# Turning h1 with a transposing DMA instead of TensorE transposes

### What does this kernel compute?

```python
h = rmsnorm(x, norm1_g)                       # h1, 1024 wide
q, k, v, g, bg, cg, xt = split(h @ w_in)      # 7 blocks of 512 columns
o_ret = silu(g) * groupnorm(retention(rotary(q), rotary(k), v))
o_conv = bg * conv3(cg * xt)
x = x + concat([o_ret, o_conv]) @ w_out
h2 = rmsnorm(x, norm2_g)
x = x + (silu(h2 @ w_gate) * (h2 @ w_up)) @ w_down
y = rmsnorm(x, norm_f_g)
```

### What does the change do?

Step P is empty on every engine. In step Y SyncE, once hb0 is written, issues one transposing DMA from hb0 straight into the tile's columns of h1T (or h1s), and then the loads that it issued before. VectorE may write hb0 again, and TensorE may use the tile, when that DMA has landed (h1_in). From group 2 on SyncE also waits until the last convolution matmul that reads the old h1T is done.

```diff
@@ _count
-        elif st == "P":
-            tp["x", T[k]] = len(tp)
+        def h1_in_place(e, t):
+            e.wait_ge(h1_in, 16 * (XO[t] + 1))
@@ tensor_program
-                if stage == "P":
-                    pe.wait_ge(hb0_done, XO[T[k]] + 1)
-                    turn(("x", T[k]), 8, lambda a: hb0[:, a * 128:(a + 1) * 128])
-                elif stage == "Z":
+                if stage == "Z":
@@ Q
-                    turned_out(pe, ("x", t))
+                    h1_in_place(pe, t)
@@ G
-                    turned_out(pe, ("x", T[-1]))
+                    h1_in_place(pe, T[-1])
@@ scalar_program
-                elif stage == "P":
-                    t = T[k]
-                    turned(act, ("x", t))
-                    act.activation(out=h1(g)[:, :, cols(t)], in_=pT[:, :, :], func=AF.Copy).then_inc(pt_free, 1)
@@ vector_program, Y
                     if i:
-                        turned(dve, ("x", BY_X[i - 1]))
+                        h1_in_place(dve, BY_X[i - 1])
@@ sync_program, Y
                     i = XO[T[k]]
+                    if 2 <= g < 4:
+                        filled(sp, last_conv(g - 2))
                     sp.wait_ge(hb0_done, i + 1)
+                    sp.dma_start_transpose(out=h1(g)[:, :, cols(T[k])], in_=hb0[:, :]).then_inc(h1_in, 16)
                     if i < 2 or 5 <= i < NT - 2:
                         load_x(i + 5 if i < 2 else i + 2)
```

More of the change, by code:

```diff
@@ L354, in build_program @@
         rf_in = [sem("rf_in%d" % i) for i in range(2)]
-        h2T_in, sc_in = sem("h2T_in"), sem("sc_in")
+        h2T_in, sc_in, h1_in = sem("h2T_in"), sem("sc_in"), sem("h1_in")
         x2_out = [sem("x2_out%d" % i) for i in range(2)]
```

### Where does the old version spend its time?

How to read it: one execution, slowest core, us unless ns; L and a number is a source line. 1 busy time by engine, 2 the same in 40 slices (tenths; PEclk the granted TensorE clock), 3 DMA queues, 4 the chain that set the end, 5 groups by cost and what they waited for, 6 DMA issues and landing times.

```text
span 942.4 us, 14011 instructions; the slowest of 8 cores (929.7 to 942.4 us)
## 1 busy us (share of the span) xinstructions
PE 845.2 (90%) x4740; PEld 439.5 (47%) x4740; DVE 345.6 (37%) x665; ACT 241.1 (26%) x463; POOL 164.4 (17%) x270
## 2 busy tenths in 40 slices
PE   0799779687996789999799999999999999999996
PEld 0355445244453445544344444444466456546652
DVE  1443747364555635764221123211322132113212
ACT  3145244332344304532221012110111011102110
POOL 2641125240453312510100010000100000000000
PEclk9899989798998979999899999999999999999999
DMA  9999106999399951798699104001120030003001
GB/s 226 226 183 174 37 23 114 177 184 174 90 175 201 128 124 48 217 273 205 180 223 214 54 22 156 1 1 34 73 84 1 35 134 1 35 23 112 1 1 67
DMA packets 82376, 104.41 MB, mean 111 GB/s; under 512 B 3522, under 2 KB 66370, under 8 KB 82308
## 3 DMA queue, kind: packets, MB, share of 16 engines
q1 hardware_dynamic: 54068, 63.41, 23.0%
q0 software_dynamic: 23344, 26.74, 21.7%
q10 hardware_dynamic: 4896, 13.37, 3.8%
HBM read 103.44 MB, written 38.34 MB: 150 GB/s over the span
## 4 chain that ended last, share of the span: by engine, by line
PE 72%; DMA 20%; DVE 4%; issue 2%; ACT 0%; POOL 0%; SPq 0%; DVEq 0%; POOLq 0%; ACTq 0%
PE pb L432 50%; PE pb L593 17%; DMA rets<-Rf 6%; DMA Rf<-sret 5%; DMA x_s<-xr 3%; DMA w_in<-w_in 2%; PE pT L449 2%; DMA xin<-x 1%; PE pb L546 1%; DMA h2T<-h_s 1%; DVE oT L752 1%; DVE Ccp L761 0%; DVE hb L908 0%; DMA xr<-x 0%; PE pb L440 0%
## 5 line engine op out<-in xcount | busy, mean ns | idle before, releaser
L432 PE MATMUL pb<-h2T,gu 128*128 128x384 bf16 (+1 forms) x1760 | 325.3, 347 | 1.7 <-DMA h2T<-h_s 1.7
L432 PEld LDWEIGHTS pb<-h2T,gu 128*128 128x128 bf16 x1760 | 172.1, 98 | 153.1 <-issue 2.2
L593 PE MATMUL pb<-wdn,aT 128*128 128x512 bf16 x748 | 162.3, 379 | 0.0
L914 DVE TENSOR_TENSOR aT<-pb,sgg 128x384 bf16<-128x384 f32 (+1 forms) x110 | 67.2, 611 | 237.6 <-PE pb L432 232.5
L715 ACT ACTIVATE sgg<-pb 128x384 bf16<-128x384 f32 (+1 forms) x110 | 58.6, 533 | 262.2 <-PE pb L432 261.6
L432 PE MATMUL pb<-h1T,w_in 128*128 128x512 bf16 x512 | 125.6, 396 | 0.1
L593 PEld LDWEIGHTS pb<-wdn,aT 128*128 128x128 bf16 x748 | 73.1, 98 | 88.0
L948 POOL TENSOR_SCALAR ms<-ss 128x1 f32<-128x1 f32 x51 | 12.7, 248 | 571.1 <-ACT junk L606 569.7
L432 PE MATMUL pb<-w_in,h1T 128*128 128x512 bf16 x384 | 97.5, 406 | 4.4 <-DMA w_in<-w_in 4.4
L606 ACT ACTIVATE junk<-xr 128x1024 bf16<-128x1024 f32 x36 | 38.1, 1059 | 178.0 <-DVE xr L921 153.1
L432 PEld LDWEIGHTS pb<-h1T,w_in 128*128 128x128 bf16 x512 | 50.2, 102 | 56.7 <-issue 10.0
(11 more groups left out here) (99 smaller groups left out, 613.2 us busy)
## 6 DMA issues: line engine op xcount, KB each, us to landing
xr<-x SPq DMA_DIRECT2D x19, 512.0 KB, 14.6
x_s<-xr ACTq DMA_DIRECT2D x17, 512.0 KB, 10.0
xr<-x_s SPq DMA_DIRECT2D x17, 512.0 KB, 5.5
y<-xr SPq DMA_DIRECT2D x17, 512.0 KB, 2.6
xin<-x SPq DMA_DIRECT2D x14, 512.0 KB, 7.5
w_in<-w_in POOLq DMA_DIRECT2D x7, 1024.0 KB, 32.1
gate_s<-w_gate POOLq DMA_DIRECT2D x4, 1408.0 KB, 24.4
up_s<-w_up POOLq DMA_DIRECT2D x4, 1408.0 KB, 29.3
```

The source lines that it names most:

```text
L432: ins = pe.matmul(bk[:, 0:N], lhsT=lhsT, rhs=rhs, start=(i == 0), stop=(i == len(chunks) - 1))
L593: ins = pe.matmul(bk[:, :], lhsT=aT[:, fc, s * 128:(s + 1) * 128], rhs=wdn[:, fc, half * 512:(half + 1) * 512], start=(fc == 0), stop=(fc ...
L914: dve.tensor_tensor(out=aT[:, fc, 0:N], in0=bk[:, 0:N], in1=sgg[fc % 2][:, 0:N], op=ALU.mult).then_inc(free_sem(("f", g, fc, 1)), 1)
```

### How fast was the old version?

| what | value |
|---|---|
| time, median of 3 runs | 944.31 us (943.94 to 944.6) |
| profiled execution | 943.93 us, span of its slowest core 942.4 us |
| PE (TensorE matmul) busy | 845.2 us, 90% |
| DVE (VectorE), ACT (ScalarE), POOL (GpSimd) busy | 37%, 26%, 17% |
| 0 to 40 us | PE busy 14.75 us, DMA share 0.99 |
| 160 to 200 us | PE busy 31.63 us, DMA share 1.02 |
| chain that ended last, by engine | PE 72%, DMA 20%, DVE 4%, issue 2% |

### Did it help?

Slower: a run takes 4.3% more time than it did.

The changed kernel takes 984.55 us (median; 981.83 to 986.37) beside 944.12 us for the kernel before: ratio 1.0429, 95% interval 1.0401 to 1.0457, 40 us slower. In some executions of these kernels the cores of one die ran at a lower clock and the time was longer; the times and ratios here leave those out.

What follows compares the result with a forecast made beforehand. In the first 425 us TensorE's in-order stream and DMA chains it waits in were taken to bound the kernel by turns. A 20 us slip less 8 and 3 us gave 9 to 11 us slower: 954 us, range 936 to 988.

Steps and rivals of the forecast that it cites:

- the size of the transfers: Five transposing DMAs at the start: first landing at 28 us, 6 to 7 us for each following, fifth near 60 us.
- the waiting in turn: Single buffer hb0 at the start: five round trips follow each other, so TensorE's stream slips by about 20 us.
- The slack at the start: TensorE at the start: 4.4 us of slack where it takes up h1s, ready at 36.2 us before.
- 8 us of transposes: TensorE after the start: removed transposes of hb take some 8 us off its time.
- 3 us of waits: TensorE's 15.4 us of waits for VectorE's rows: 3 us more credited as gain.
- The way to the other side: Transposing transfers landing within 3 us in the crowded start: nothing slips, about 935 us; chance of faster 0.25.

### Why the prediction had the direction right and the size wrong

Predicted were 954 us, measured 984.55 us: slower, as forecast, but by 40 us and not by 10.

**Main cause.** At the start five tiles of h1 are turned one after another through a single row buffer, each by a DMA of 256 KB that runs beside the weight loads. They took 22.8, 12.4, 13.2, 13.4 and 10.8 us; with VectorE's writes between them the fifth tile was ready at 94.4 us, where TensorE's turn had it at 36.2 us, and TensorE's stream stood 52 us behind. Turning those five tiles with TensorE again, and only them, removed the whole loss: 936.8 us, 0.9928 of the kernel before.

**The step that failed: the size of the transfers.** The prediction put the first landing at 28 us and each further transfer at 6 to 7 us, so that the fifth lands near 60 us. The first landed at 38.9 us (11 us later), and the four others took 12.4 us in the mean, together about 24 us more: that is the 34 us between 60 and 94.4. The 6 to 7 us came from a row with 8.5 us for ScalarE's stores of the same 256 KB, but those were in runs of 2 KB, and between 130 and 425 us, where the weight queue held 34% of the DMA engines. At the start that queue held 95.6% in the third transfer, and the new transfer writes 1,024 runs of 256 bytes. A plain copy in 2 KB runs at the start took 7.2 to 7.6 us, which is about what was predicted; one in 256-byte runs took 12.5 to 13.3 us, the same as the transposing one. So an equal number of bytes was taken for an equal transfer, and the number of pieces and the neighbours were left out.

**What makes them slow: the weight loads.** With six weight loads held back until the five tiles were turned, the last three transfers landed in 3.1 us each, and the kernel took 960.2 us. With five row buffers, so that nothing waits for a landing, the tiles still came about 10 us apart and the kernel took 968 to 977 us: the waiting in turn, which the prediction had as the mechanism, is real but the smaller part, about 14 of the 58 us by which the fifth tile was late. From ScalarE's queue, without the x loads ahead, the transfers took 6.7 to 18.1 us and the kernel 987.9 us; the one of 6.7 us ran while the weight queue held 48.0% of the DMA engines, the one after it, of 14.8 us, while it held 91.6%. For the first transfer the cause stays open: weight loads and SyncE's own first loads ran beside it in every run (1.72 and 2.67 MB in the changed kernel), and it took 18 to 25 us. The Trainium skill ("DMA: Bandwidth & Descriptors", Queues, rings and completion order) says that a DMA engine takes its queues in turn, packet by packet. The traces show that both queues advance together, but neither packets nor bytes in a fixed proportion: in the third transfer 1,854 packets of weights (1.87 MB) passed with 1,108 of SyncE's queue (0.44 MB), and beside a copy in 2 KB runs 977 (0.99 MB) with 213 (0.54 MB).

**The slack at the start.** The prediction let 4.4 us of TensorE's wait for weights absorb some of the delay. With the fifth tile 58 us late, TensorE's stream slipped by 52 us (a step reached at 68.6 us before is reached at 120.7 us), so some 6 us were absorbed, near what was put.

**The gain was right in sum, in part by luck.** Predicted were 8 us of transposes and 3 us of waits. From that step to the feed-forward part the changed kernel is 11.6 us shorter. TensorE's transposes of hb took 18.7 us there before and 10.8 us after, so the 8 us came as predicted. The 3 us of waits did not: TensorE is idle for 60.9 us there before and 60.6 us after. The 15.4 us for VectorE's rows of h1 are gone, but 31.3 us of waits for the residual x rows stand where there were none; whether the new transfers, which share SyncE's queue with those loads, delay them is not shown. The other 3.5 us are matmuls that took less time in sum; those on h1T and w_in, for one, took 397 ns in the mean before and 387 ns after. Why they did is not shown.

**The way to the other side.** The prediction saw the kernel faster if a transfer landed within 3 us even in the crowded start. It took 3.1 us when the weight loads paused, and about four times that where it was needed.

### What carries over to other kernels?

Price a DMA that takes over an engine's work by its pieces and by what runs on the DMA engines at that moment, not by its bytes: 256 KB in 256-byte runs took 3.1 us while the weight loads paused and 12 to 13 us beside them; in 2 KB runs beside them it took 7.2 to 7.6 us. Where a start waits for loads, keep the work on engines that idle there anyway, and hand it to the DMA later, where the latency is hidden: with the first five tiles turned by TensorE and the other twelve by DMA the kernel took 936.8 us, the only version faster than the kernel before. A single buffer between producer and transfer turns each latency into a link of the chain, but look first at the latency.

### What was not expected of the hardware?

- The transposition itself cost nothing that shows: a plain copy into the same 256-byte runs took 12.5 to 13.3 us where the transposing DMA took 12.4 to 13.4 us (transfers two to four of the start). The Trainium skill ("DMA: Bandwidth & Descriptors", Why small descriptors are slow (HBM only)) says that transfers within SBUF do not suffer from small descriptors; beside weight loads they did, 12.5 to 13.3 against 7.2 to 7.6 us, and the measurement decides.
- Issuing can block the issuing engine: the first transposing issue held SyncE for 12.79 us, and with five row buffers, so that the next were issued without waiting for a landing, each of the four held it 7.5 to 8.9 us, where 1.2 to 1.5 us is usual.
